# Feed-forward gate and up as seven block products, and layer 1's modulation sums moved to the down projection

## The chip, the core and the metric

The kernel is one program on one NeuronCore of a Trainium2 chip. The metric is the device time of one execution in microseconds (us), lower is better. Five engines work beside each other, each through its own list of instructions in order: TensorE (PE; its weight loads are shown apart as PEld), VectorE (DVE), ScalarE (ACT), GpSimd (POOL) and SyncE (SP). They meet by semaphores: an instruction waits until a counter has reached a value. DMA transfers are issued by SP, ACT or POOL, and count on a semaphore when they have landed.

## The reference, cut to what matters

The program computes two transformer blocks on 512 rows of 1024 values, in float32. The change touches the feed-forward part of the first block and one side work beside it, the modulation of the second block:

```python
# first_block: h is 512 x 1024, FFN_HIDDEN is 2816
hn = rms_norm(h, norm2_g[layer])
h = h + (jax.nn.silu(hn @ w_gate[layer]) * (hn @ w_up[layer])) @ w_down[layer]
return rms_norm(h, norm_f_g)
...
# second_block: two layers i, six modulation vectors each (N_MOD = 6)
sc = jax.nn.silu(c)
scc = jax.nn.silu(c_ctx)[None]
mod_l = jnp.split((sc @ mod_w[i] + mod_b[i])[:, None, :], N_MOD, axis=-1)
mod_c = jnp.split((scc @ mod_w[i] + mod_b[i])[:, None, :], N_MOD, axis=-1)
h_l = modulate(x, norm_mix[i], mod_l[0], mod_l[1])
h_c = modulate(ctx, norm_mix[i], mod_c[0], mod_c[1])
```

`mod_w` is 1024 x 6144 for each layer. The product with it has two rows only (`sc` for the rows `x`, `scc` for the rows of the context).

## The kernel before, in words

The program is a list of stages. At the end of a stage all engines meet. Two stages matter here.

**feed** is the class `GatedTurned`: gate and up, turned, so that 128 hidden columns stand on the partitions and the 512 rows in the free dimension. The hidden 2816 columns are 11 blocks of 256. Each block is two halves of 128 columns, each half a gate unit and an up unit: 44 units of eight matmuls 128x128 by 128x512, accumulated over the eight parts of the inner 1024 in one PSUM bank (`unit`, line 3081). ACT takes the gate's bank with a silu (line 3116), DVE multiplies the up's bank with it into the result (line 3125). The first half of the columns of units 0 and 1 is done before the stage begins, in the stage before (`begin`). A float32 matmul of the program shows as two MATMUL and two LDWEIGHTS instructions in the trace, here and everywhere below.

Weights come through a ring of six slots of 1 MB each (`Ring`). SP issues the loads in order, and load n waits until the slot of load n-6 is given back, which PE does by a drain after each block (`weights_used`, two slots for a block). A block is 2 MB, so three blocks fit.

**ModSums** works beside feed. It makes `sc @ mod_w` for both layers: six rounds (layer l, third r of the 6144 columns). POOL loads `mod_w` in 48 chunks of 1 MB (128 rows by 2048 columns) into three slots (line 1144). For each chunk DVE makes two steps, one for `sc` and one for `scc`: it multiplies the chunk by a scalar for each partition and adds it to an accumulator 128x2048 (line 1185 for the first chunk of a round, line 1187 for the others), 96 steps in all, spread over 20 places between the units of feed. Behind each round PE sums the accumulator over its partitions (the picks, line 1164), DVE adds the bias (line 1200), PE turns the result (line 1170), and DVE copies it to columns (line 1206). ACT stores some of the rows.

**down** follows: `Together(start, shrink)`. `start` is a `Load` (line 1078): POOL loads `norm_f_g` and the context rows `ctx` and waits until they have landed. `shrink` is a `Linear`: two column blocks of 512 by 22 parts of the inner 2816, in 1 MB pieces of four parts through the same ring. Block 0 is done slot by slot (line 329: 32 matmul instructions for each of its slots 0 to 4, 16 for the last), block 1 by row tiles (line 358, 44 instructions for each of four tiles). DVE adds the residual (line 3429), and a `RowAndTileNorm` behind the last block makes the norm of the context and of the rows; POOL stores raw rows to `rows_away` (lines 662 and 668) as soon as `ctx` is there.

Of the kernel before, what the change touches and what calls it, by code (L numbers as in the profile page):

```python
# [19 lines left out]
ALU = mybir.AluOpType  # L20
# [206 lines left out]
class Ring:  # L227
# [41 lines left out]

    def lend(self, loads):  # L270
# [13 lines left out]
class Linear(Stage):  # L284


    def __init__(self, k, lhs, nk, w, width, tiles, take, owners=None, rows=P, norm=None):
# [12 lines left out]
        self.begun, self.between, self.after = 0, None, None  # L300

    def gpsimd(self, pool, ch):
        if self.stores:
            self.norm.gpsimd(pool)
# [12 lines left out]
    def tensor(self, pe):  # L317
        k, u0 = self.k, 0
        for c0, cn, slots in self.blocks[:-1] if self.norm else self.blocks:
            for si, (k0, kn, n) in enumerate(slots):  # L320
# [16 lines left out]
                else:  # L337
                    k.rg.released(last)
            u0 += len(self.tiles)
# [8 lines left out]
    def last_block(self, pe, u0):  # L348
# [3 lines left out]
        for i, t in enumerate(self.tiles):  # L352
            self.banks.may_fill(pe, u0 + i)
            for k0, kn, n in slots:
# [7 lines left out]
            self.banks.filled(last)  # L362
            for p in self.norm.behind.get(i, ()):
                self.norm.turn(pe, p)
        pe.drain().then_inc(k.weights_used, 1)

    def _take(self, eng, name, ch):
        u = 0
        for c0, cn, _ in self.blocks:
            for i, t in enumerate(self.tiles):  # L370
                if self.banks.owners[u] == name:
                    self.banks.await_full(eng, u)
# [7 lines left out]
    def vector(self, dve, ch):  # L380
        self._take(dve, "dve", ch)
# [3 lines left out]
    def scalar(self, act, ch):  # L385
        self._take(act, "act", ch)
        if self.norm:
            self.norm.scalar(act, ch)

# [211 lines left out]
class RowAndTileNorm:  # L601
# [4 lines left out]
    def __init__(self, k, sets, gain, hn, done, ctx_landed, away, late):  # L606
# [13 lines left out]
    def scalar(self, act, ch):  # L620
# [3 lines left out]
        for i in range(ST):  # L624
            self.done(act, i)
# [480 lines left out]
class ModSums:  # L1106
# [5 lines left out]
    ROUNDS = [(l, r) for l in range(2) for r in range(3)]  # L1112
    HOOKS = 20

    def __init__(self, k, A, dram, bank, slots, acc, biases):
        self.k, self.A, self.dram, self.bank, self.slots, self.acc, self.biases = k, A, dram, bank, slots, acc, biases
        n = len(self.ROUNDS)
        self.last = [next(h for h in range(self.HOOKS) if 16 * i + 15 in self.steps(h)) for i in range(n)]
# [4 lines left out]
        self.stored = k.mods_stored.reserve(16 * 16)  # L1123

    def steps(self, h):
        total = 16 * len(self.ROUNDS)
        return range(h * total // self.HOOKS, (h + 1) * total // self.HOOKS) if h < self.HOOKS else range(0)

    def stores(self, i):

        return (0, 1, 2, 3) if i % 3 else ()
# [4 lines left out]
    def gpsimd(self, pool):  # L1136
        k, A = self.k, self.A
        for n in range(DK * len(self.ROUNDS)):
            i, c = n // DK, n % DK
            l, r = self.ROUNDS[i]  # L1140
# [2530 lines left out]
```

## Time and profile before

| what | us |
|---|---|
| median of 3 runs (lowest, highest) | 2047.57 (2043.98, 2049.14) |
| span of the profiled execution | 2041.3 |
| median less that span | 6.3 |
| PE busy in it | 1919.5 (94% of the span) |
| DVE busy | 1113.7 (55%) |
| ACT busy | 643.1 (32%) |
| POOL busy | 250.0 (12%) |
| stage feed, from its first product on PE to the end of its last DVE instruction | 387.9 to 702.8 |
| stage down, first product to the end | 703.6 to 858.4 |

Of the profiled execution the span is the time that is given; the runs are timed from outside and come to a median of 6.3 us more. The page gives busy time by engine, the span in 40 slices, the DMA queues, the chain that ended last and the costliest groups. PE is busy nearly throughout, but that is an average over stages with different limits: what ends the waits has to be read stage by stage.

### The profile page before, as it was taken

Reading aid. Unit: us, or ns where it says so; the run is one execution under the profiler, and the core shown is the slowest. Engines: PE = TensorE matmul, PEld = TensorE weight load, DVE = VectorE, ACT = ScalarE, POOL = GpSimd, SP = SyncE. Lnnn points to the kernel's source line nnn. Section 1 sums busy time; section 2 is a strip of 40 time slices with the busy share of each in tenths; the row PEclk is TensorE's granted clock in tenths of the full one; section 3 lists DMA queues with packets and bytes.
Section 4 is the critical chain, followed back from the end, with each engine's and each line's share of the span. In section 5 each row is a group of like instructions: output and inputs, shape, how many; then the busy total and the mean of one; then the engine's idle time right before and its main releaser. Section 6 shows DMA issues by size and latency. Waiting matters only on the chain.

```text
span 2041.3 us, 28960 instructions
## 1 busy us (share of the span) xinstructions
PE 1919.5 (94%) x11010; PEld 1050.4 (51%) x11010; DVE 1113.7 (55%) x1860; ACT 643.1 (32%) x1274; POOL 250.0 (12%) x260
## 2 busy tenths in 40 slices
PE   7999999999999999999999999899997999999993
PEld 4544875544444444555655774543335578645330
DVE  2001772387787401257773652667765757457774
ACT  2011661200000000242222650346652656323551
POOL 3000110011111100002200001611102000041101
PEclk9999999999999999999999999999998989999997
DMA  8633101477666421410210102679967020039995
GB/s 264 160 83 124 54 12 42 144 247 260 224 240 245 147 101 41 131 40 12 83 42 1 63 2 84 243 313 340 357 257 260 1 83 2 35 130 371 380 418 197
DMA packets 105559, 318.11 MB, mean 156 GB/s; under 512 B 8967, under 2 KB 42919, under 8 KB 86992
## 3 DMA queue, kind: packets, MB, share of 16 engines
q1 hardware_dynamic: 75008, 184.79, 25.2%
q0 software_dynamic: 25168, 112.53, 15.5%
q10 hardware_dynamic: 5248, 18.94, 2.3%
q8 instruction: 90, 1.47, 0.3%
q14 instruction: 45, 0.37, 0.1%
HBM read 285.72 MB, written 35.76 MB: 157 GB/s over the span
## 4 chain that ended last, share of the span: by engine, by line
PE 74%; issue 8%; DVE 6%; DMA 5%; PEld 5%; PEldq 1%; ACT 1%; POOL 1%; DVEq 0%; ACTq 0%; POOLq 0%; SPq 0%
PE ps L3081 15%; PE ps L2512 7%; PE ps L358 7%; PE ps L1703 6%; PE ps L329 6%; PE ps L833 5%; PE ps L879 4%; PE ps L2882 4%; PE ps L854 4%; PE ps L2533 3%; PE ps L1679 2%; DMA X<-moe_rows,row_token 2%; PEld ps L1426 2%; PE ps L1426 1%; PE ps L2504 1%
## 5 line engine op out<-in xcount | busy, mean ns | idle before, releaser
L3081 PE MATMUL ps<-wide 128*128 128x512 f32 (+1 forms) x736 | 306.5, 575 | 1.9 <-issue 1.7
L3081 PEld LDWEIGHTS ps<-wide 128*128 128x128 f32 x736 | 138.3, 190 | 166.2 <-issue 164.1
L2512 PE MATMUL ps<-wide,X 128*32 x448 | 199.2, 598 | 2.1 <-DVE X L2683 2.1
L2512 PE MATMUL ps<-Z,X 128*32 128x512 f32 x1344 | 199.6, 598 | 0.0
L1703 PE MATMUL ps<-wide 128*128 128x512 f32 (+1 forms) x384 | 148.9, 544 | 0.5 <-issue 0.5
L1187 DVE SCALAR_TENSOR_TENSOR Z<-Z,wide 128x2048 f32<-128x2048 f32 x56 | 131.6, 2350 | 2.8
L833 PE MATMUL ps<-T 64*128 64x256 f32 (+1 forms) x888 | 109.7, 377 | 8.7 <-DVE nm L972 6.8
L1426 PE MATMUL ps<-wide 128*128 128x512 f32 x256 | 113.8, 602 | 2.1 <-issue 1.0
L2512 PEld LDWEIGHTS ps<-wide,X 128*32 128x32 f32 x448 | 47.2, 110 | 125.4 <-issue 125.4
L393 ACT ACTIVATE T<-ps 128x512 f32<-128x512 f32 (+2 forms) x139 | 70.8, 537 | 129.3 <-PE ps L1426 111.5
L904 ACT ACTIVATE T<-T,nm 128x768 f32<-128x768 f32 (+3 forms) x112 | 86.7, 775 | 77.3 <-DVE nm L972 77.3
L1703 PEld LDWEIGHTS ps<-wide 128*128 128x128 f32 x384 | 72.1, 191 | 69.0 <-issue 65.6
L3116 ACT ACTIVATE Z<-ps 128x512 f32<-128x512 f32 x22 | 13.1, 597 | 289.7 <-PE ps L3081 289.7
L3429 DVE TENSOR_TENSOR X<-ps,X 128x512 f32<-128x512 f32 x16 | 11.1, 691 | 171.1 <-PE ps L329 98.5
L2533 PE MATMUL ps<-T,gw 128*32 x328 | 100.7, 592 | 2.3 <-DVE X L2690 1.4
L833 PEld LDWEIGHTS ps<-T 64*128 64x128 f32 x888 | 86.2, 192 | 30.2 <-issue 14.0
L395 DVE COPY T<-ps 128x512 f32<-128x512 f32 (+2 forms) x113 | 69.6, 636 | 58.5 <-PE ps L1426 47.8
L879 PE MATMUL ps<-T,Z 128*64 128x128 f32 x1504 | 98.9, 278 | 0.4 <-ACT wide L920 0.4
L358 PE MATMUL ps<-wide 128*128 128x512 f32 x224 | 97.6, 593 | 0.3
L2533 PE MATMUL ps<-X,gw 128*32 128x512 f32 x208 | 93.5, 592 | 0.0
L2533 PE MATMUL ps<-wide,gw 128*32 128x512 f32 x208 | 93.5, 592 | 0.0
L502 ACT ACTIVATE T<-X 128x1024 f32<-128x1024 f32 x24 | 25.3, 1056 | 199.3 <-DVEq L3470 128.9
(408 smaller groups left out, 3380.9 us busy)
## 6 DMA issues: line engine op xcount, KB each, us to landing
wide<-in_experts SPq DMA_DIRECT2D x64, 1024.0 KB, 9.5
Z<-in_mod_w POOLq DMA_DIRECT2D x32, 1024.0 KB, 5.3
T<-in_experts SPq DMA_DIRECT2D x32, 1024.0 KB, 11.5
X<-in_mod_w POOLq DMA_DIRECT2D x16, 1024.0 KB, 5.5
moe_out<-X ACTq DMA_DIRECT2D x28, 512.0 KB, 8.4
wide<-in_w_gate SPq DMA_DIRECT2D x22, 512.0 KB, 5.4
wide<-in_w_up SPq DMA_DIRECT2D x22, 512.0 KB, 6.5
wide<-in_w_in SPq DMA_DIRECT2D x10, 1024.0 KB, 10.4
```

What stands on the lines that cost most here:

```text
L329: last = pe.matmul(self.banks.bank(u0 + i)[0:self.rows, 0:cn], self.lhs(k0 + c, t), w[:, c, :], start=(k0 + c == 0), stop=(k0 + c == self. ...
L358: last = pe.matmul(self.banks.bank(u0 + i)[:, 0:cn], self.lhs(k0 + c, t), w[:, c, :], start=(k0 + c == 0), stop=(k0 + c == self.nk - 1))
L833: last = pe.matmul(self.S(i, h)[:, at:at + m], q, keys, start=True, stop=True)
L854: last = pe.transpose(self.t.bank(c)[:, b * P:(b + 1) * P], src, k.ident[:, :])
L879: last = pe.matmul(k.ps[64 * h:64 * h + 64, 7, t * P:(t + 1) * P], u["values"][b](h), self.PT[:, j % 2, h, b * P:(b + 1) * P], start=(b * ...
L904: last = act.activation(p, p, ACT.Exp, scale=-1.0, bias=k.nm[:, pi % 2, c:c + 1], accum_out=k.den[:, pi % 2, c:c + 1])
L1187: ins = dve.scalar_tensor_tensor(acc, w, by, acc, ALU.mult, ALU.add)
L1426: last = pe.matmul(self.banks.bank(u), w, k.HT[:, c, 0:SEQ], start=(c == 0), stop=(c == DK - 1))
L1703: last = pe.matmul(self.lin.bank(u)[:, 0:cn], k.HT[:, c, t * P:(t + 1) * P], w[:, c % 4, :], start=(c == 0), stop=(c == DK - 1))
L2512: last = pe.matmul(ps[rows, t % 2, :], mo.xT[:, c, rows], w_rows, start=(c == 0), stop=(c == DK - 1))
L2533: last = pe.matmul(ps[rows, 5 + hf, :], mo.hidT[:, c, rows], w_rows, start=(c == 0), stop=(c == 1))
L3081: last = pe.matmul(self.gu.bank(u)[:, columns], w, self.rhs(c)[:, columns], start=(c == 0), stop=(c == DK - 1))
```

## The change

The class `GatedWinograd` takes the place of `GatedTurned`. A unit is now a 256-column block of gate or of up, 22 units in all, and both the inner 1024 and the 512 rows and the 256 columns are halved: the product of 2x2 blocks by 2x2 blocks is made with seven block products in place of eight (Winograd's form of Strassen's scheme). Each product is four matmuls 128x128 by 128x256. For it DVE makes four sums of weight blocks for each unit (128x512 each, line 3381 of the kernel after), four sums of row blocks once (128x1024 each, line 3384), three sums of results for each unit (128x256 each, line 3406), and one gating multiplication for each 256-column block (128x1024, line 3428). ACT copies the products 1, 5, 6, 7 and 4 out of PSUM, since later products go on in the same bank (line 3351), and makes the silus (lines 3369 and 3371; product 4's copy is a silu for gate). Products 1 and 2 of units 0 and 1 are done before the stage begins.

The row sums live in slots 0 and 1 of the ring (`rg.skip(2)`), so that four slots are left for weights during feed.

`ModSums` takes its rounds as an argument. `FeedMods` does layer 0's three rounds beside feed (48 steps, two slots), `DownMods` layer 1's three rounds beside down, with two rows in its first round and one row in the other two (16, 8 and 8 steps), two slots in runs of 2 KB and hooks in `Linear`. In down, POOL's loads of `mod_w` stand behind `start` and ahead of the stores to `rows_away`.

```diff
 class Linear(Stage):
     def tensor(self, pe):
...
+                if self.side:
+                    self.side.tensor(pe, si)
             u0 += len(self.tiles)
...
     def last_block(self, pe, u0):
...
             self.banks.may_fill(pe, u0 + i)
+            if self.side:
+                self.side.free(pe, i)
...
             self.banks.filled(last)
+            if self.side and i < 2:
+                self.side.tensor(pe, len(slots) + i)
...
     def vector(self, dve, ch):
+        if self.side:
+            self.side.vector(dve, ch)
         self._take(dve, "dve", ch)
...
 class ModSums:
-    ROUNDS = [(l, r) for l in range(2) for r in range(3)]
-    HOOKS = 20
...
+    def rows(self, i):
+        l, r = self.rounds[i]
+        return (0, 1) if l == 0 or r == 0 else (0,)
...
+class FeedMods:
+    LAST = 6
+    def round(self, u):
+        return u // (self.LAST + 1), u % (self.LAST + 1)
...
+    def vector(self, dve, ch, u):
+        i, at = self.round(u)
+        if at == 0 and i:
+            self.sums.columns(dve, i - 1)
+        if i == len(self.sums.rounds):
+            return
+        if at == self.LAST:
+            self.sums.add(dve, i)
+        else:
+            self.sums.sum(dve, ch, i, -(-16 * at // self.LAST), -(-16 * (at + 1) // self.LAST))
...
+class DownMods:
+    def tensor(self, pe, at):
+        if at in (3, 4):
+            self.sums.pick(pe, at - 3)
+        if at in (4, 5):
+            self.sums.turn(pe, at - 4)
+        if at == 6:
+            self.sums.pick(pe, 2)
+        if at == 7:
+            self.sums.turn(pe, 2)
+    def free(self, pe, i):
+        if i:
+            self.sums.all_taken(pe, i - 1)
+    def vector(self, dve, ch):
+        self.sums.sum(dve, ch, 0, 0, 16)
+        self.sums.sum(dve, ch, 1, 0, 8)
+        self.sums.add(dve, 0)
+        self.sums.sum(dve, ch, 2, 0, 4)
+        self.sums.columns(dve, 0)
+        self.sums.add(dve, 1)
+        self.sums.sum(dve, ch, 2, 4, 8)
+        self.sums.columns(dve, 1)
...
+class GatedWinograd(Stage):
+    def product(self, pe, p, u, bank, w, x, first):
+        for c in range(4):
+            ins = pe.matmul(bank, w[:, c, :], x[:, c, :], start=(first and c == 0), stop=(c == 3),
+                            skip_group_check=not first)
+        ins.then_inc(self.k.win.full[p].sem, 1)
...
+    def five(self, pe, u):
+        if u >= 2:
+            self.await_added(pe, "12", u - 2)
+        self.await_sum(pe, u, 0)
+        if u == 0:
+            self.await_tsum(pe, 0)
+        self.product(pe, "5", u, self.bank_e(u), self.sums[:, u % 2, 0], self.tsums[:, 0], True)
+    def six(self, pe, u):
+        self.await_kept(pe, "1", u)
+        self.await_sum(pe, u, 2)
...
+    def three(self, pe, u):
+        self.await_kept(pe, "5", u)
+        self.await_sum(pe, u, 3)
...
+    def seven(self, pe, u):
+        self.await_kept(pe, "6", u)
...
+    def four(self, pe, u):
+        self.await_kept(pe, "7", u)
...
+        if u % 2:
+            first = self.slots[u // 2][0]
+            pe.drain().then_inc(self.k.weights_used, 4 if first % SLOTS == 2 and u > 1 else 2)
     def tensor(self, pe):
...
+            if u >= 2:
+                self.one(pe, u)
+            if u:
+                self.four(pe, u - 1)
+            if u >= 2:
+                self.two(pe, u)
+            self.side.tensor(pe, u)
+            self.five(pe, u)
+            self.six(pe, u)
+            self.three(pe, u)
+            self.seven(pe, u)
+        self.four(pe, self.units - 1)
     def scalar(self, act, ch):
...
+            if u < self.units:
+                self.side.scalar(act, u)
+                if v >= 0:
+                    self.await_added(act, "22", v)
+                self.keep(act, "5", u, self.fives, self.bank_e(u))
+                self.keep(act, "6", u, self.held(u)[:, 1, :], self.bank_a(u))
...
+    def weight_sums(self, dve, u, first=False):
+        k, buf = self.k, self.sums[:, u % 2]
+        if u >= 2:
+            self.await_full(dve, "7", u - 2)
+        if u % 2 == 0:
+            for n in self.slots[u // 2]:
+                k.rg.await_landed(dve, n)
+        self.sum(dve, u, 0, self.weights(u, 0, 1), self.weights(u, 1, 1), ALU.add)
...
     def vector(self, dve, ch):
...
+        for u in range(self.units + 1):
+            v = u - 1
+            if u + 1 < self.units:
+                self.weight_sums(dve, u + 1)
+            if v >= 0:
+                self.await_kept(dve, "5", v)
+                self.await_kept(dve, "7", v)
+                self.add_to(dve, "22", v, 3, self.fives)
+            if v >= 0 and v % 2:
...
+                dve.tensor_tensor(self.out(j), self.gate[:, j % 2, :], self.up, ALU.mult).then_inc(k.win.gated.sem, 1)
+            if u < self.units:
+                self.await_kept(dve, "1", u)
+                self.await_full(dve, "2", u)
+                self.add_to(dve, "11", u, 0, self.bank_c(u))
+                self.side.vector(dve, ch, u)
+                self.await_kept(dve, "6", u)
+                self.await_full(dve, "3", u)
+                self.add_to(dve, "12", u, 1, self.bank_e(u))
```

How the instructions stand on the engines is shown at three places; a row is a line of the kernel, the operation, result and operands by the program's names (`Z`, `wide`, `T`, `HT` are large buffers, `ps` is PSUM), the shape, and how many of them follow each other. The first place is PE in feed, from the first unit on; before:

```order
L3081 MATMUL ps<-wide 128x256 x24
L3081 MATMUL ps<-wide 128x512 x64
L1164 MATMUL ps<-Z,wide 32x512 x8
L3081 MATMUL ps<-wide 128x512 x16
L1170 MATMUL ps<-ident,Z 128x128 x4
```

And after, from the products that are begun early up to the first of unit 1 (a product is four of these):

```order
L3264 MATMUL ps<-wide 128x256 x8
L3264 MATMUL ps<-wide,Z 128x256 x16
L3264 MATMUL ps<-wide 128x256 x4
L3264 MATMUL ps<-wide,Z 128x256 x16
L3264 MATMUL ps<-wide 128x256 x12
```

All matmuls of feed are 256 columns wide now; those that read `Z` (weight sums) stand between those that read weights as they were loaded, and the next unit's products 1 and 2 stand around the last unit's product 4. The second place is DVE in feed, at its start; before, the gating multiplication and steps of the modulation sums alternate:

```order
L3125 TENSOR_TENSOR T<-ps,Z 128x512
L1185 TENSOR_SCALAR Z<-Z,wide 128x2048 x2
L1187 SCALAR_TENSOR_TENSOR Z<-Z,wide 128x2048 x2
L3125 TENSOR_TENSOR T<-ps,Z 128x512
L1187 SCALAR_TENSOR_TENSOR Z<-X,wide,Z 128x2048 x2
```

After, the sums of rows and weights for units 0 and 1 come first, then the first sum of results and the first three steps:

```order
L3384 TENSOR_TENSOR wide<-wide 128x1024
L3381 TENSOR_TENSOR Z<-wide 128x512 x2
L3384 TENSOR_TENSOR wide<-wide 128x1024
L3381 TENSOR_TENSOR Z<-Z,wide 128x512
L3381 TENSOR_TENSOR Z<-wide,Z 128x512
L3384 TENSOR_TENSOR wide<-wide 128x1024 x2
L3381 TENSOR_TENSOR Z<-wide 128x512 x2
L3381 TENSOR_TENSOR Z<-Z,wide 128x512
L3381 TENSOR_TENSOR Z<-wide,Z 128x512
L3406 TENSOR_TENSOR Z<-ps,Z 128x256
L1190 TENSOR_SCALAR Z<-Z,wide 128x2048 x2
L1192 SCALAR_TENSOR_TENSOR Z<-X,wide,Z 128x2048
```

DVE now has work that PE's first products wait for, ahead of everything else. The third place is down; on PE before:

```order
L1170 MATMUL ps<-ident,Z 128x128 x4
L329 MATMUL ps<-wide,T 128x512 x88
L358 MATMUL ps<-wide,T 128x512 x44
L533 MATMUL ps<-ident,Z 128x128 x16
L358 MATMUL ps<-wide,T 128x512 x22
```

and after, with the same matmuls under lines 336 and 369, the picks (line 1206) and the turns (line 1227):

```order
L336 MATMUL ps<-wide,T 128x512 x64
L1206 MATMUL ps<-Z,wide 32x512 x8
L336 MATMUL ps<-wide,T 128x512 x16
L1206 MATMUL ps<-Z,wide 32x512 x4
L1227 MATMUL ps<-ident,Z 128x128 x4
L336 MATMUL ps<-wide,T 128x512 x8
L1227 MATMUL ps<-ident,Z 128x128 x4
L369 MATMUL ps<-wide,T 128x512 x22
L1206 MATMUL ps<-Z,wide 32x512 x4
L369 MATMUL ps<-wide,T 128x512 x22
L1227 MATMUL ps<-ident,Z 128x128 x4
```

Three picks and three turns now stand in the stream, two of each within or right behind block 0. On POOL in down, before:

```order
L1078 DMA Z<-in_norm_f_g 128x1024
L1078 DMA X<-in_ctx 128x2x1024
L662 DMA rows_away<-X 128x2x1024
L668 DMA rows_away<-X 128x1024 x3
```

and after:

```order
L1099 DMA Z<-in_norm_f_g 128x1024
L1099 DMA X<-in_ctx 128x2x1024
L1163 DMA wide<-in_mod_w 128x4x512 x8
L1170 DMA wide<-in_mod_b 2x2x256 x4
L1163 DMA wide<-in_mod_w 128x4x512 x8
```

The 24 loads of `mod_w` (of which two pieces of eight stand here) and their biases have been put between the load of `ctx` and the stores to `rows_away`.

## Rows read from the trace of the kernel before

**Rows 1.** Page, chain that ended last: share of the span by engine.

```profile
PE 74%; issue 8%; DVE 6%; DMA 5%; PEld 5%; PEldq 1%; ACT 1%; POOL 1%; DVEq 0%; ACTq 0%; POOLq 0%; SPq 0%
```

**Rows 2.** Windows in feed and in the two halves of down.

```profile
core 0: us, PE busy (x) PEld busy (x) DVE busy (x) ACT busy (x) POOL busy (x), PEclk, DMA share, GB/s
488.00:588.00 100.00, 99.12 (x259) 42.65 (x258) 79.51 (x49) 4.18 (x7) 13.74 (x24) 1.00 0.71 244
703.50:780.00 76.50, 76.35 (x178) 33.67 (x179) 2.69 (x4) 4.06 (x7) 2.00 (x3) 1.00 0.35 123
780.00:858.00 78.00, 78.00 (x207) 36.44 (x206) 14.42 (x28) 12.30 (x26) 1.63 (x3) 1.00 0.21 69
```

**Rows 3.** Groups within feed, 387.8 to 702: busy, mean ns of one | idle before.

```profile
L3081 PE MATMUL ps<-wide 128*128 128x512 f32 (+1 forms) x704 | 299.2, 584 | 1.5 <-issue 1.3 <-PEq L3559 0.2
L1187 DVE SCALAR_TENSOR_TENSOR Z<-Z,wide 128x2048 f32<-128x2048 f32 x56 | 131.6, 2350 | 2.8
L1164 PE MATMUL ps<-Z,wide 128*32 128x512 f32 x96 | 11.5, 598 | 0.5 <-issue 0.5
L1170 PE MATMUL ps<-ident,Z 128*128 128x128 f32 x20 | 3.2, 280 | 0.3
```

**Rows 4.** Timeline ahead of feed: start, length, engine, group.

```profile
378.73 3.32 PEld L3081 LDWEIGHTS ps<-wide 128*128 128x128 f32 x16 [1.16 <-issue]
378.76 3.69 PE L3081 MATMUL ps<-wide 128*128 128x256 f32 x16 [0.36 <-issue]
```

**Rows 5.** Groups by form, whole span: DVE and ACT operations of the new kinds.

```profile
L3055 DVE TENSOR_TENSOR Z<-T 128x512 f32<-128x512 f32 x8 | 5.5, 692 | 0.3
L3026 DVE TENSOR_TENSOR T<-Z,hgain 128x256 f32<-128x256 f32 x2 | 0.8, 414 | 0.0
L996 DVE TENSOR_TENSOR wide<-ps,wide 128x256 f32<-128x256 f32 x4 | 1.7, 422 | 1.0 <-ACT wide L920 1.0
L3009 DVE TENSOR_TENSOR Z<-Z 128x1024 f32<-128x1024 f32 x6 | 7.3, 1218 | 9.8 <-DMA Z<-moe_out,token_rows 9.8
L2626 ACT ACTIVATE Z<-ps 128x256 f32<-128x256 f32 x28 | 10.7, 381 | 23.1 <-PE ps L2512 23.0
```

**Rows 6.** Timeline later in the program: PE behind a DVE result.

```profile
1152.86 0.69 DVE L996 TENSOR_TENSOR wide<-ps,wide 128x512 f32<-128x512 f32 x1
1153.66 0.20 PEld L863 LDWEIGHTS ps<-ident,T 128*128 128x128 f32 x2 [1.39 <-issue]
```

**Rows 7.** One tile, the chunks of `mod_w` in `Z`: issue to landing.

```profile
DMA to landing us min/median/max: 5.1/5.3/10.3
```

**Rows 8.** One tile, the weights `w_up` in the ring: issue to landing.

```profile
DMA to landing us min/median/max: 4.9/6.5/13.2
```

**Rows 9.** Timeline in feed: POOL behind a DVE step.

```profile
395.73 2.60 DVE L1185 TENSOR_SCALAR Z<-Z,wide 128x2048 f32<-128x2048 f32 x2
398.63 0.53 POOL L1144 DMA_DIRECT2D Z<-in_mod_w  x1 [9.06 <-DVE Z L1185]
```

**Rows 10.** Timeline of down's first 80 us, PE and POOL.

```profile
703.55 11.00 PE L329 MATMUL ps<-wide,T 128*128 128x512 f32 x25 [0.74 <-DVEq L3559]
703.79 0.57 POOL L1078 DMA_DIRECT2D Z<-in_norm_f_g  x1 [32.64 <-DVEq L3559]
704.36 0.73 POOL L1078 DMA_DIRECT2D X<-in_ctx  x1
712.99 0.71 POOL L662 DMA_DIRECT2D rows_away<-X  x1 [7.90 <-DMA X<-in_ctx]
719.53 59.82 PE L329 MATMUL ps<-wide,T 128*128 128x512 f32 x139
```

**Rows 11.** Windows around two idle times of PE later in the program.

```profile
1325.10:1328.40 3.30, 3.30 (x18) 3.30 (x17) 2.85 (x14) 0.00 (x0) 0.00 (x0) 0.50 1.02 432
1544.70:1553.90 9.20, 0.00 (x0) 0.00 (x0) 4.59 (x5) 1.44 (x3) 7.22 (x8) 0.62 0.94 346
1553.90:1560.50 6.60, 4.95 (x12) 3.03 (x13) 4.95 (x7) 1.89 (x5) 0.30 (x2) 0.50 1.03 407
```

More of the change, by code:

```diff
@@ L1106, with __init__ @@
 class ModSums:
[L1112 to L1118 removed]
+    def __init__(self, k, A, dram, rounds, slots, accs, banks, modrow, biases):
+        self.k, self.A, self.dram, self.rounds, self.slots = k, A, dram, rounds, slots
+        self.accs, self.banks, self.modrow, self.biases = accs, banks, modrow, biases
+        n = len(rounds)
         self.landed = [k.mod_landed[s].reserve(16 * len(range(s, n * DK, len(slots)))) for s in range(len(slots))]
@@ L1214, in scalar, with pick @@
-    def scalar(self, act, h):
-        k = self.k
-        for i, last in enumerate(self.last):
-            if h == last + 2 and self.stores(i):
-                l, r = self.ROUNDS[i]
+    def pick(self, pe, i):
+        k, rows = self.k, self.rows(i)
+        pe.wait_ge(k.mods_used.sem, self.used + DK * (i + 1))
+        if i and self.banks[i] == self.banks[i - 1]:
+            pe.wait_ge(k.mods_taken.sem, self.taken + i)
+        for x in rows:
+            for j in range(4):
+                ins = pe.matmul(k.ps[32 * j:32 * j + 32, self.banks[i], :], k.pick[:, x, :], self.accs[i][:, x, 512 * j:512 * j + 512],
+                                start=(x == 0), stop=(x == rows[-1]))
+        ins.then_inc(k.mods_full.sem, 1)
@@ L3072, in __init__ @@
             self.slots.append(s)
-        self.chunks = 2 * len(blocks)
-        self.gu = Banks(k, ["act", "dve"] * self.chunks, 0, 6, turn=4)
-        self.begun = set()
-    def unit(self, pe, u, columns):
-        k, s, half, which = self.k, self.slots[u // 4], u // 2 % 2, u % 2
-        for c in range(DK):
-            w = k.rg.slot(s[c // 4]).rearrange("p (c a n) -> p c a n", c=4, a=2)[:, c % 4, which, half * P:(half + 1) * P]
-            last = pe.matmul(self.gu.bank(u)[:, columns], w, self.rhs(c)[:, columns], start=(c == 0), stop=(c == DK - 1))
-        return last
+        assert all(n % SLOTS >= 2 for s in self.slots for n in s)
@@ new lines, in __init__, with weights @@
+        self.units = 2 * len(blocks)
+        w = k.win
+        n = self.units
+        self.full = {p: w.full[p].reserve(n) for p in w.full}
+        self.kept = {p: w.kept[p].reserve(n) for p in w.kept}
+        self.added = {p: w.added[p].reserve(n) for p in w.added}
+        self.summed, self.tsummed = w.summed.reserve(4 * n), w.tsummed.reserve(4)
+        self.silus, self.gated = w.silus.reserve(len(blocks)), w.gated.reserve(len(blocks))
+    def weights(self, u, kh, ih):
+        n = self.slots[u // 2][kh]
+        return self.k.rg.slot(n).rearrange("p (c a n) -> p c a n", c=4, a=2)[:, :, u % 2, ih * P:(ih + 1) * P]
@@ L3107, in gpsimd @@
-    def gpsimd(self, pool, ch):
-        self.side.gpsimd(pool)
+        for u in range(self.units):
+            if u % 2 == 0 and u:
+                k.rg.await_landed(pe, self.slots[u // 2][0])
+                k.rg.await_landed(pe, self.slots[u // 2][1])
+            if u >= 2:
+                self.one(pe, u)
+            if u:
+                self.four(pe, u - 1)
+            if u >= 2:
+                self.two(pe, u)
+            self.side.tensor(pe, u)
[3 more added lines that the diff above has]
+            self.seven(pe, u)
```

325 lines of the change are left out of this document (222 added, 103 removed).

## Prediction, before the changed kernel was run

> **What bounds the kernel now.** I read the chain that ended last first: PE holds 74% of it [rows 1], so the question in each stage is what PE does there and what it waits for. Then the windows. In feed PE is busy 99.12 of 100 us while DVE is busy 79.51, and in down PE is busy 76.35 of 76.5 and 78.00 of 78.0 us, with DVE at 2.69 and 14.42 [rows 2]. Both stages are set by PE alone, at a granted clock of 1.00. Inside feed the products are 299.2 us, the picks of the modulation sums 11.5 and the turns 3.2; PE's idle time there is some 2 us [rows 3]. So products taken away shorten feed by their whole time, as long as DVE, which had a fifth of feed free, brings its new sums in time; and work put into down costs nothing on DVE itself, only where PE now waits for it.
>
> **Removed products.** A full matmul instruction is spaced by the run of 139 in down: (59.82 - 0.59)/138 = 0.429 us [rows 10]; one of 256 columns by the run of 16 ahead of feed: (3.69 - 0.38)/15 = 0.221, or half of 0.429 = 0.215 [rows 4]. I take 0.215, because 16 short ones start with a latency; 0.221 is the other end. Before, feed's own window holds 672 full and 32 half instructions (704 in rows 3): 672 x 0.429 + 32 x 0.215 = 295.3. After there are 22 units x 7 products x 4 matmuls x 2 = 1232 instructions, of which 32 are done ahead of the stage: 1200 x 0.215 = 257.5. **-37.8** (with 0.221: -30). That the 256-column matmul hides its weight load is seen in rows 4, where 16 loads of 3.32 in all lie within 3.69 of matmuls. The Trainium skill, "TensorE: Matmul & The Clock Gate", Part 3, says that weight loads overlap matmuls in flight only where their row groups differ. By that rule 1200 loads would come on top and the kernel would be far slower; rows 4 show full-array loads overlapped, so it gets no chance.
>
> **Picks and turns.** 96 pick instructions were 11.5 us, 0.12 each; 80 are left, because two rounds of layer 1 have one row: **-1.9**. The turns are the same number. Whether they stand in feed or in down changes nothing, since PE is full in both.
>
> **Start of feed.** DVE must make sums before PE's product 5 of unit 0. A 128x512 sum is 0.69, one of 128x1024 1.22, one of 128x256 0.42 [rows 5]; PE starts about 0.1 after DVE's end (1152.86 + 0.69 = 1153.55, weights at 1153.66 [rows 6]). Before product 5: 1.22 + 0.69 + 0.1 = 2.0 of waiting. Before product 6 DVE has done 1.22 + 0.69 + 0.69 + 1.22 + 0.69 = 4.5, PE 2.0 + 8 x 0.215 = 3.7: 0.8. Product 4 stands right behind product 7 of unit 0, whose result ACT has to copy first (0.38 [rows 5], and some 0.5 to and fro): 0.95. Then product 3 of unit 1 needs ACT's copy of product 5, and this waits until DVE has added unit 0's result 22. That stands behind DVE's sums for units 0, 1 and 2 and three modulation steps, 4.0 of row sums and 8.3 of weight sums with 5 us of steps and the small ones, which ends some 4.4 after PE is there. Sum **+8.2** (4 to 10).
>
> **End of feed.** The last product 4 waits for ACT's copy (0.95), and the last gating multiplication is 1.22 where 0.69 stood: **+1.6**.
>
> **The middle of feed.** A block (two units) is 56 x 2 x 0.215 = 24.0 us of PE. DVE has 8 x 0.69 + 6 x 0.42 + 1.22 + 1 of waits and starts = 10.3, and 4.4 modulation steps for each block on average, 5.3 while a round runs, at 2.37 (2.35 [rows 3] and the gap): 10.4 to 12.6, so 20.7 to 22.9; the worst block has six steps, 24.5. ACT's copies are 10 x 0.38 with silus, far below. So DVE is under PE by a few us per block and lags by 0.5 in the worst; PE has some 3 us of slack at product 3. With four weight slots a block's load begins when PE has given back the block before last, and DVE reads it one unit (12.0 us) earlier than PE does. From the drain, 3.9 into a unit, to DVE's read there are about 8.5; the median landing was 6.5, the longest 13.2 [rows 8]. Some blocks will be a few us late, partly inside the slack: **+2** (0 to 12).
>
> **Down.** POOL's first load of `mod_w` stands behind the landing of `ctx`, which now shares DMA with more `w_down` than before, since more of the ring is free for it: 712.99 - 703.55 = 9.4 [rows 10], and 2 more by choice (0 to 4), so the first issue is at +11.4 after PE's start and the first landing at +17. A load was 5.1 at least and 5.3 in the median [rows 7]. POOL issues 0.30 after DVE's last step on the slot (395.73 + 2.60 = 398.33, POOL at 398.63 [rows 9]). There are two slots where feed had three, so the load is on the path: slot n is read, freed, loaded and read again. With two rows (4.74 of DVE) a pair of chunks takes 4.74 + 0.3 + 5.3 = 10.3, with one row 2.37 + 0.3 + 5.3 = 8.0, where DVE alone would need 9.5 and 4.7. Followed chunk by chunk: round 0 ends at +57.5, round 1 at +89.5, half of round 2, the columns and the add of round 1 at +106.4. PE comes to the first pick behind four slots, 4 x 32 x 0.429 = +54.9: waits 2.7. To the second behind one more, 57.6 + 1.9 + 13.7 = +73.2: waits 16.4. To the turn of round 1 at +98: waits 8.5. The third pick stands behind a tile of 18.9 us and does not wait. **+27.6**. The two rows that could price a load of 1 MB are those of `mod_w` and of `w_up`, 6.5 in the median [rows 8]; by it the waits are 43. I take 5.3, since down moves 123 and then 69 GB/s where feed moved 244 [rows 2]. The load is split in runs of 2 KB rather than 8 KB, which no row prices on POOL's queue. The other bound is a load that is never late, with 6 us of waits (rival B).
>
> What stands behind PE's waits is only PE's own work; DVE does its sums ahead of the residuals, and these have room for it, as PE's last block uses other banks. POOL's stores to `rows_away` now stand behind all loads, about 110 us later, but within the stage or the start of the next. If their cover is gone they cost at the end of the stage about the 8 us that `ctx` took to come; I give that nothing, since POOL ends at about +130 of 180.
>
> **The clock.** After 9.2 us of idle PE the granted clock stood at 0.62 and, for the next 6.6 us, at 0.50; and in 3.3 us elsewhere at 0.50 [rows 11]. 0.50 is 1.2 GHz, half of 2.4. Six us at half clock lose about 3. The two long waits of down and the start of feed could each bring one: **+7** (2 to 12).
>
> **Sum.** -37.8 - 1.9 + 8.2 + 1.6 + 2 + 27.6 + 7 = +6.7, so a span of 2041.3 + 6.7 = 2048.0. The runs' median is 6.3 above the profiled span, so I predict 2047.6 + 6.7 = **2054** for the median. About 0.3% (6 us) is what a measurement of this kernel can tell from no change.
>
> **The rivals.** A is the case above, two waits in down that eat the gain: 2047 to 2068, chance 0.55.
>
> B, faster: the loads of down come in time, and DVE's steps alone set the pace. Then round 0 ends at +55, round 1 at +74, and the waits are 6 with no loss of clock behind them: 6.7 - 21.6 - 5 = -20, **2028**. For it speaks that down leaves the DMA engines idle for two thirds [rows 2], against it that no `mod_w` load took under 5.1 [rows 7]. The two late waits grow by 8 and 4 us for each us of a one-row chunk, which is (2.37 + 0.3 + landing)/2: 4.0 in A. From A the sum comes to zero at a chunk of 3.7 (a landing of 4.7), and a gain shows under about 3.2 (3.7). Chance 0.22, 2022 to 2038.
>
> C, slower still: in feed DVE or the late weights are the bound, because the four slots leave 8.5 us for a load of 6.5 to 13.2 and DVE has 1 to 3 us to spare. With 2 to 3 us in each of 10 blocks on top of A: **2077**, 2068 to 2090. For it speaks the DVE sum, 22.9 of 24.0 while a round runs; against it that the modulation stops in the last unit of each round. Chance 0.15.
>
> D, the loads land a little sooner than any in rows 7, in 4.4 us, as the DMA engines are less busy: a one-row chunk is 3.5, the late waits lose 12 x 0.5 and the first goes, so 20 us of waits, and with 6 for the clock the sum is -2: **2046**, chance 0.08. The Trainium skill, "DMA: Bandwidth & Descriptors", section "Anatomy of one DMA — SWDGE (gpsimd) path", gives for POOL's transfers a fixed 2.0 us and 436 KB more per us, which makes, as an estimate, the same 4.4 us for 1 MB; the fastest here took 5.1 [rows 7], so the trace does not bear it out so far.
>
> **How the numbers follow.** Faster by over 0.3% (below 2041) is B and a little of D: 0.25. Slower (above 2053.7) is half of A and C: 0.45. The rest, 0.30, is within. The range 2028 to 2075 leaves out the lower half of B and the upper half of C. A's own is 2047 to 2068.
>
> **What the profile after would show.** Feed about 280 us long (314.2 - 37.8 - 7.7 of picks and turns + 11.8), with 1200 products at 0.215, PE idle at its start for 8 us and little in the middle; DVE nearly full in it, at over 85%. In down three gaps of PE ahead of the pick of round 0 (3 us), the pick of round 1 (16) and the turn of round 1 (8), each ended by DVE, and DVE in turn waiting for `mod_w`; landings of 5.3 there. PEclk at 0.5 for some us behind the long gaps. Wrong it would be if landings in down are under 4 (then D or B), if they are 6.5 and over (then slower, near 2070), or if PE waits in each block of feed for a weight sum or a landing (C).

## The result, and the profile after

The changed kernel takes 2061.18 us in the median of 4 runs (2057.62 to 2066.03); the kernel before, beside it, 2047.15. The ratio is 1.0074, with a 95% interval of 1.0054 to 1.0094. It is slower, by 14.0 us; the prediction was +6.7 (2054) with a range of 2028 to 2075.

The two windows of the kernel after are feed and down, each from one meeting of the engines to the next. So down here includes the last norm and stores; the table of the kernel before ended it at PE's last product, 858.4, and the meeting behind it is at 868.2:

```profile
core 0: us, PE busy (x) PEld busy (x) DVE busy (x) ACT busy (x) POOL busy (x), PEclk, DMA share, GB/s
391.10:672.60 281.50, 273.51 (x1260) 231.33 (x1260) 206.91 (x227) 52.47 (x133) 19.57 (x36) 0.99 0.49 165
672.60:881.30 208.70, 174.21 (x492) 79.62 (x492) 95.36 (x81) 21.19 (x44) 29.48 (x44) 0.93 0.61 213
```

A second profiled execution of the kernel before, taken with the experiments, has in the same windows:

```profile
391.40:707.20 315.80, 312.68 (x824) 137.61 (x824) 231.50 (x138) 14.42 (x23) 41.87 (x72) 1.00 0.65 227
707.20:872.00 164.80, 162.65 (x448) 75.95 (x448) 22.06 (x41) 21.18 (x43) 4.70 (x8) 1.00 0.31 104
```

Feed became 34.3 us shorter, down 43.9 longer. PE is busy 12 us more in down, but idle for 34 of its 208.7 us, where it was idle for 2; and its granted clock there fell from 1.00 to 0.93. Here is PE's timeline at feed's start and in down, whose first 80 us answer to [rows 10]; the bracket gives the idle time and what ended it:

```profile
393.02 8.83 PE L3264 MATMUL ps<-wide,Z 128*128 128x256 f32 x32 [2.01 <-DVE Z L3381]
402.32 1.99 PE L3264 MATMUL ps<-wide 128*128 128x256 f32 x8 [0.47 <-ACT Z L3351]
410.06 5.41 PE L3264 MATMUL ps<-wide,Z 128*128 128x256 f32 x16 [2.29 <-ACT Z L3351]
...
672.67 55.20 PE L336 MATMUL ps<-wide,T 128*128 128x512 f32 x128 [1.84 <-DVEq L3887]
731.98 3.50 PE L1206 MATMUL ps<-Z,wide 128*32 128x512 f32 x16 [4.11 <-DVE Z L1192]
735.41 14.00 PE L336 MATMUL ps<-wide,T 128*128 128x512 f32 x32
768.18 1.93 PE L1206 MATMUL ps<-Z,wide 128*32 128x512 f32 x8 [18.77 <-DVE Z L1192]
...
785.70 1.12 PE L1227 MATMUL ps<-ident,Z 128*128 128x128 f32 x4 [6.83 <-DVE Z L1219]
...
881.30 1.33 PE L1769 MATMUL ps<-wide 128*32 128x256 f32 x16 [3.92 <-POOLq L3887]
882.91 8.33 PE L1802 MATMUL ps<-wide 128*128 128x512 f32 x16 [0.27 <-issue]
891.08 5.32 PE L1811 MATMUL ps<-T,gw 128*128 128x256 f32 x16
```

The three waits in down, 4.11, 18.77 and 6.83, are 29.7 us. The row of 881.30 is a fourth wait that the prediction had not counted: the next stage's first matmuls wait for POOL's own queue. The brackets of the three waits name DVE, but DVE itself stands behind loads; the chain that ended last shows it (start, length, what):

```profile
673.48 10.83 DMA X<-in_ctx
684.60 0.77 POOL wide L1163
685.37 9.13 DMA wide<-in_mod_w
694.52 2.36 DVE Z L1192
...
732.22 6.70 DMA wide<-in_mod_w
738.94 2.36 DVE Z L1192
741.59 5.46 DMA wide<-in_mod_w
747.07 2.36 DVE Z L1192
749.72 7.52 DMA wide<-in_mod_w
757.26 2.36 DVE Z L1192
...
873.63 3.96 DMA rows_away<-X
877.62 3.64 POOLq L3887
```

From 732 on, in the one-row rounds, each step of 2.36 stands between two loads of 5.5 to 7.5: a load that waits for a slot, then the step that waits for the load. And at the stage's end POOL's drain takes 3.64 us behind the last store. The loads of `mod_w` in down and the waits that answer to [rows 7], as DMA issues (count, size, median us to landing) and as DVE's waits (total, times, longest):

```profile
wide<-in_mod_w POOLq DMA_DIRECT2D x24, 1024.0 KB, 5.9
```

```profile
DVE Z L1192 <- DMA wide<-in_mod_w: 35.8, 18, 4.9
```

Behind the waits the granted clock is low, 0.52 to 0.60, as in [rows 11]: windows of the kernel after, in the columns of the first fence.

```profile
732.00:736.00 4.00, 4.00 (x18) 0.93 (x19) 1.29 (x1) 0.00 (x0) 0.76 (x1) 0.60 1.05 398
768.00:773.00 5.00, 4.82 (x15) 2.03 (x16) 2.21 (x3) 0.00 (x0) 1.51 (x2) 0.53 0.59 197
785.00:790.00 5.00, 4.30 (x9) 2.33 (x10) 2.44 (x3) 0.00 (x0) 0.71 (x1) 0.52 0.77 273
```

### The profile page after: what moved, and what is told of

It reads as the page before. It is cut to its first block, busy times and chain, and to the rows that moved or that the text cites. A ratio compares the mean times of both kernels' runs of the same rounds, so it can differ in the third digit from the quotient of the medians.

```text
span 2064.2 us, 30325 instructions
## 1 busy us (share of the span) xinstructions
PE 1903.7 (92%) x11490; PEld 1155.9 (56%) x11490; DVE 1162.7 (56%) x1990; ACT 681.1 (33%) x1384; POOL 251.8 (12%) x260
## 4 chain that ended last, share of the span: by engine, by line
PE 58%; DMA 9%; DVE 6%; issue 4%; POOL 1%; PEldq 1%; ACT 1%; PEld 0%; POOLq 0%; DVEq 0%; SPq 0%; ACTq 0%
PE ps L3264 12%; PE ps L369 7%; PE ps L2635 7%; PE ps L1826 6%; PE ps L854 3%; PE ps L3005 3%; DMA X<-moe_rows,row_token 3%; DMA wide<-in_mod_w 3%; PE ps L900 3%; PE ps L875 3%; PE ps L2656 2%; PE ps L336 2%; PE ps L1802 2%; DVE Z L1192 2%; PE ps L1086 1%
## 5 line engine op out<-in xcount | busy, mean ns | idle before, releaser
L3264 PE MATMUL ps<-wide,Z 128*128 128x256 f32 x704 | 159.6, 385 | 4.3 <-ACT Z L3351 2.3
L1826 PE MATMUL ps<-wide 128*128 128x512 f32 (+1 forms) x384 | 150.5, 549 | 0.5 <-issue 0.5
L3264 PEld LDWEIGHTS ps<-wide,Z 128*128 128x128 f32 x704 | 135.4, 193 | 26.4 <-issue 4.9
L3264 PE MATMUL ps<-wide 128*128 128x256 f32 x528 | 120.8, 381 | 2.4 <-ACT Z L3351 0.9
L3351 ACT ACTIVATE Z<-ps 128x256 f32<-128x256 f32 x110 | 41.9, 383 | 226.0 <-PE ps L3264 223.3
L1826 PEld LDWEIGHTS ps<-wide 128*128 128x128 f32 x384 | 73.2, 194 | 69.5 <-issue 65.6
L3264 PEld LDWEIGHTS ps<-wide 128*128 128x128 f32 x528 | 99.2, 190 | 20.9 <-issue 6.2
L854 PEld LDWEIGHTS ps<-T 64*128 64x128 f32 x888 | 87.6, 195 | 29.9 <-issue 14.4
```

The source lines that it names most:

```text
L854: last = pe.matmul(self.S(i, h)[:, at:at + m], q, keys, start=True, stop=True)
L1826: last = pe.matmul(self.lin.bank(u)[:, 0:cn], k.HT[:, c, t * P:(t + 1) * P], w[:, c % 4, :], start=(c == 0), stop=(c == DK - 1))
L3264: ins = pe.matmul(bank, w[:, c, :], x[:, c, :], start=(first and c == 0), stop=(c == 3), skip_group_check=not first)
```

## Experiments

Three theories stood at first. The load theory: in down every load waits for one of two slots, so the loads' time paces the sums, and PE waits for these. The steps theory: DVE's own steps and the places of the picks set the pace. The late-start theory: only the late start behind `ctx` counts. The table has the results; feed and down are windows between the meetings of the engines.

| run | median us | ratio to before (95%) | feed | down |
|---|---|---|---|---|
| before, second profile | 2052.61 (one run) | | 315.8 | 164.8 |
| the change | 2061.18 | 1.0074 (1.0054 to 1.0094) | 281.5 | 208.7 |
| e1_quarter | 2023.39 | 0.9881 (0.9865 to 0.9898) | 281.6 | 171.6 |
| e2_four_slots | 2037.46 | 0.9956 (0.9936 to 0.9976) | 281.5 | 184.2 |
| e3_early | 2059.09 | 1.0047 (1.0031 to 1.0064) | 281.6 | 208.0 |
| e4_drain | 2056.40 | 1.0044 (1.0029 to 1.0058) | 281.5 | 204.4 |
| e5_slots_hooks_drain | 2019.66 | 0.9864 (0.9840 to 0.9887) | 281.6 | 174.7 |
| e6_and_start | 2018.81 | 0.9871 (0.9850 to 0.9891) | 277.3 | 172.3 |
| e7_contiguous | 2058.36 | 1.0059 (1.0039 to 1.0079) | 281.6 | 204.2 |
| e8_start | 2054.94 | 1.0044 (1.0024 to 1.0063) | 277.3 | 208.0 |
| e10_all_in_feed | 2051.36 | 1.0017 (1.0002 to 1.0033) | 320.7 | 164.7 |

**e1_quarter: a quarter of the loads and sums in down.**

```diff
-        for n in range(DK * len(self.rounds)):
-            i, c = n // DK, n % DK
+        for n in range(self.dk * len(self.rounds)):   # dk = 2 in down, DK = 8 in feed
+            i, c = n // self.dk, n % self.dk
...
-        self.sums.sum(dve, ch, 0, 0, 16)
-        self.sums.sum(dve, ch, 1, 0, 8)
+        self.sums.sum(dve, ch, 0, 0, 4)
+        self.sums.sum(dve, ch, 1, 0, 2)
```

> Layer 1's modulation sums in down take only the first two of eight chunks of each round (6 loads and 8 steps in place of 24 and 32), so its modulation has other values; picks, turns, stores and their places stay. If the loss lies in the waits for these sums (load theory and its rivals in down alike), PE's waits in down go (30 us), with some 6 us of half clock behind them and 1.5 us of POOL's drain: about 2023 us. If the loss lay elsewhere (feed, contention, later stages), it would stay above 2050.

Measured 2023.39, down 171.6: 37 us of down's 44 hang on these sums. Down is still 6.8 above before; picks and turns are 5.9 of it (below, e5). With most of the loss in down gone, what is left is feed's gain. The window of down, in the columns of the first fence:

```profile
671.40:843.00 171.60, 168.31 (x492) 77.63 (x492) 38.81 (x57) 21.17 (x43) 17.38 (x26) 1.00 0.43 149
```

The same 492 matmul instructions keep PE busy for 168.3 us here, at a granted clock of 1.00, and for 174.2 in the change, at 0.93: 5.9 us of the change's down are the low clock behind the waits.

**e2_four_slots: two slots more.**

```diff
-                                     [k.HT[:, 4 * i:4 * i + 4, 0:SEQ] for i in range(2)], accs, [5, 6, 7],
+                                     [k.HT[:, 4 * i:4 * i + 4, 0:SEQ] for i in range(2)]
+                                     + [quarters(k.Z[:, 1024 + 2048 * i:3072 + 2048 * i]) for i in range(2)], accs, [5, 6, 7],
```

> Two more slots for the loads of the modulation weights in down, nothing else. Load theory (with two slots each load is on the path, 5.9 us and more per reuse): then DVE's steps or the queue set the pace, 4.7 us per chunk of two rows and about 2.6 per chunk of one row; PE's three waits shrink from 30 to about 9 us (4, 4 and 1), half clock with them: about 2037 us. Steps theory (DVE's own steps and the places of the picks set the waits): no change, 2061. Late-start theory (only the first load behind the context counts): no change, 2061.

Measured 2037.46. PE's waits in down are now 0.16, 5.33 and 2.74:

```profile
727.15 1.92 PE L1206 MATMUL ps<-Z,wide 128*32 128x512 f32 x16 [0.16 <-DVE Z L1192]
...
748.34 1.93 PE L1206 MATMUL ps<-Z,wide 128*32 128x512 f32 x8 [5.33 <-DVE Z L1192]
...
762.56 0.66 PE L1227 MATMUL ps<-ident,Z 128*128 128x128 f32 x4 [2.74 <-DVE Z L1219]
```

Down is 24.5 us shorter, so the load theory holds and its two rivals, which said 2061, fall. The two slots that were added lie in another buffer, with runs of 8 KB where the first two have 2 KB; e7 below puts both slots there and finds at most a few us, so the number of slots is what counts. The single load got slower meanwhile, 5.9 to 8.8 in the median, with four under way at a time:

```profile
wide<-in_mod_w POOLq DMA_DIRECT2D x12, 1024.0 KB, 8.8
Z<-in_mod_w POOLq DMA_DIRECT2D x12, 1024.0 KB, 8.9
```

So it is not the time of one load alone that counts, but how many are under way in it.

**e3_early: the first two loads ahead of the wait for `ctx`.**

```diff
         for dst, src in self.pairs:
             pool.dma_start(dst, src).then_inc(self.k.small_landed.sem, 16)
+        if self.ahead:
+            self.ahead(pool)      # the first two chunks of round 0
         pool.wait_ge(self.k.small_landed.sem, self.base + 16 * len(self.pairs))
```

> Two slots as in the change, but the first two loads are issued ahead of the wait for the context, about 11 us earlier. Load theory: the wait at the first pick goes (4 us), the second shrinks by the rest of the shift to about 13, the third stays at 7: about 2051 us. Late-start theory: the waits all but go, about 2028. Steps theory: as the load theory within 2 us, so this run does not tell that one apart.

The 2051 of the load theory was missed: 2059.09, and down is 208.0. The loads are issued 10 us earlier, but POOL's timeline shows the first slot free only 17.6 us later:

```profile
672.49 1.54 POOL L1163 DMA_DIRECT2D wide<-in_mod_w  x2
690.10 0.75 POOL L1174 DMA_DIRECT2D wide<-in_mod_w  x1 [16.07 <-DVE Z L1201]
```

In the change it was issued at 684.60 and free at 693.59, which against the stage's start (672.6 there, 670.9 here) is 21.0 and 19.2. The early loads come into a burst of four loads of `w_down` (3.5 MB) and the context, and landed only 14.4 and 17.7 us after their issue, where the change's first two took 6.0 and 9.1. So the shift shrank from 10 to 1.8 us, and the waits stayed at 4.10, 17.11 and 6.88. By the trace the start is late because of that burst, more than because of the order on POOL; no run took the burst away.

**e4_drain: one more drain on POOL, behind its last load.**

```diff
     def gpsimd(self, pool):
         self.sums.gpsimd(pool)
+        pool.drain()
```

> The change as it is, with one more drain on POOL behind its last modulation load in down. If POOL's drain at the end of the stage takes time for each DMA that it issued since the last drain (8 took 0.70 us before, 44 took 3.64 after: 0.083 each), the drain at the end falls to about 0.6 us and the stage ends 3 us sooner: about 2058 us, seen surely only in the trace. If it waits for the last transfers, it stays at 3.6.

Measured 2056.40. The next stage no longer waits for POOL but for ACT, 1.19 us, where the change waited 3.92 for POOL:

```profile
872.65 1.07 PE L1770 MATMUL ps<-wide 128*32 128x256 f32 x16 [1.19 <-ACTq L3888]
874.01 7.11 PE L1803 MATMUL ps<-wide 128*128 128x512 f32 x16 [0.29 <-issue]
880.95 5.32 PE L1812 MATMUL ps<-T,gw 128*128 128x256 f32 x16
```

In the trace of e4 the added drain takes 3.15 us for 38 DMAs, hidden, and the one at the stage's end 0.53 for 6. The rival, that the drain waits for the last transfers, falls: these are the same here. The gain is read from the trace; by the runs the intervals of e4 and the change still overlap, and down, 4.3 us shorter, does not tell the drain apart: the three waits, whose loads e4 did not touch, are 4.3 us shorter too (25.5). In e1, with 26 DMAs in the stage, the drain took 2.17:

```profile
840.81 2.17 POOLq L3888
```

**e5_slots_hooks_drain: e2 and e4 together, and the second pick and two turns later.**

```diff
-        if at in (3, 4):
-            self.sums.pick(pe, at - 3)
-        if at in (4, 5):
-            self.sums.turn(pe, at - 4)
+        if at in (3, 5):
+            self.sums.pick(pe, at // 4)
+        if at in (5, 6):
+            self.sums.turn(pe, at - 5)
```

> Four slots, the drain behind the loads, and on PE the second pick with the first turn one place later (behind the last slot of block 0), the second turn behind tile 0. Load theory, now with DVE's steps as the next limit (4.74 and 2.37 us a chunk): with four slots 5.3 and 2.7 us of waits were left at the second pick and turn because DVE was not done; moved by 6.9 us and more, all waits of PE in down are under 1 us, POOL's drain at the end is 0.6, no half clock in down: 2037 - 8 - 3 - 1 = 2025 us. If something else than DVE's steps ended those waits, they come back at the new places and the time stays at 2034.

Measured 2019.66, faster than the kernel before by 1.4%. Down is 174.7, 9.5 shorter than in e2; the medians of the two differ by more, 17.8, and their two profiled executions by 11.3. The waits left are 0.42 and, not expected, 2.23 at the third pick, which PE now reaches sooner. Its timeline at these two, and the window of down:

```profile
725.17 1.92 PE L1206 MATMUL ps<-Z,wide 128*32 128x512 f32 x16 [0.42 <-DVE Z L1192]
...
771.21 1.06 PE L1206 MATMUL ps<-Z,wide 128*32 128x512 f32 x8 [2.23 <-DVE Z L1192]
```

```profile
669.50:844.20 174.70, 170.00 (x492) 78.41 (x492) 95.05 (x81) 21.19 (x43) 27.91 (x44) 0.99 0.69 255
```

The window has the same 95 us of DVE and the same 44 instructions of POOL as the change, and 34 us less. That DVE's steps are the next limit holds for the two-row round alone: there they follow each other without a load between them. In the one-row rounds loads are still in the chain that ended last, with four slots too, and the wait of 2.23 stands behind the last of these rows (start, length, what):

```profile
746.43 11.17 DMA Z<-in_mod_w
757.63 2.36 DVE Z L1192
...
760.27 8.51 DMA Z<-in_mod_w
768.80 2.36 DVE Z L1192
```

Picks and turns (1.92, 1.06, 0.66, 0.60, 1.06 and 0.60 in its timeline) are 5.9.

**e6_and_start and e8_start: another order at the start of feed**, on top of e5 and of the change.

```diff
+            ends = (0, 1, 4, 8, 11, 14, 16) if i == 0 else [-(-16 * x // self.LAST) for x in range(self.LAST + 1)]
+            self.sums.sum(dve, ch, i, ends[at], ends[at + 1])
...
-            if u + 1 < self.units:
+            if u + 1 < self.units and u != 1:
                 self.weight_sums(dve, u + 1)
...
                 self.add_to(dve, "22", v, 3, self.fives)
+            if u == 1:
+                self.weight_sums(dve, 2)
```

> As the run with slots, later picks and drain, and in feed the modulation steps of round 0 begin with 0 in unit 0 and 1 in unit 1 (in place of 3 and 3), and the weight sums of unit 2 stand behind the sum for result 22 of unit 0. Feed-start theory (product 3 of unit 1 waits for DVE by 2.4 us, and the clock is at 0.91 for 20 us behind it): 3 to 4 us less, about 2021 us; PE's gap at that product is gone. If DVE is so full that the moved steps make PE wait later in round 0, no gain: 2025.

> The change with the other order at the start of feed alone (steps of round 0 later, sum for result 22 of unit 0 ahead of the weight sums of unit 2). Feed-start theory: PE's gap of 2.7 us at product 3 of unit 1 goes, with the lost clock behind it feed is 3 to 4 us shorter: about 2057. If DVE is full, the wait comes back within round 0: 2061.

Both feeds are 277.3 in place of 281.6: the gap of 2.29 at product 3 of unit 1 is gone, and with it 2 us, most of them half clock behind it. This is read from the traces. By the runs e8 (2054.94, with the change's down) lies below the change, but the intervals of their ratios overlap; between e5 and e6 (2019.66 and 2018.81) the runs do not tell.

**e7_contiguous: the two slots in a buffer with runs of 8 KB.**

```diff
-                                     [k.HT[:, 4 * i:4 * i + 4, 0:SEQ] for i in range(2)], accs, [5, 6, 7],
+                                     [quarters(k.Z[:, 1024 + 2048 * i:3072 + 2048 * i]) for i in range(2)], accs, [5, 6, 7],
```

> The change with its two slots in another buffer, where a row of a slot is one run of 8 KB in place of four runs of 2 KB. If the short runs make the loads slow (5.9 us in the median, 5.5 at least, where feed's loads in one run took 5.0 to 5.3), landings fall by about 0.5 us and PE's waits by 12 x 0.25 + 1 = 4 us: about 2057. If the loads are slower because of w_down's loads beside them, nothing changes: 2061.

The median landing fell from 5.9 to 5.3, the waits to 4.02, 14.43 and 5.66, down to 204.2:

```profile
Z<-in_mod_w POOLq DMA_DIRECT2D x24, 1024.0 KB, 5.3
```

That is as expected, but inconclusive for the time: e4 and e8, which leave these loads as they were, had waits of 25.5 and 27.8 (4.09, 15.23, 6.13 and 5.46, 14.78, 7.51) where the change had 29.7. The landing is shown to be shorter; how much of the waits it is worth beyond scatter is not shown.

**e10_all_in_feed: the new products with all six rounds beside feed.**

```diff
-    LAST = 6
+    PICK = (4, 8, 12, 16, 18, 20)
...
+            if begin[i] <= u < h:
+                self.sums.sum(dve, ch, i, 4 * (u - begin[i]), 4 * (u - begin[i]) + 4)
...
-        feed_mods = FeedMods(ModSums(k, A, scratch["mods"], [(0, r) for r in range(3)], ...
+        feed_mods = FeedMods(ModSums(k, A, scratch["mods"], [(l, r) for l in range(2) for r in range(3)], ...
```

> The new products, but all six rounds of modulation sums beside feed (rounds of 16, 16, 16, 16, 8 and 8 steps, four steps in each unit), none in down. DVE then has about 5.2 + 4 x 2.37 = 14.7 us in each unit of 12 us of PE, and the one-row rounds load four chunks of at least 4 us in a unit. If DVE bounds feed then (the rival C of the prediction, made sure): feed 326 us in place of 281.6, down 165 as before: about 2060 us, and PE waits in every unit. If DVE's steps still found room in feed: feed about 290, 2025 us, and the move to down would have been for nothing.

Measured 2051.36. Feed is 320.7, 39 us longer than without layer 1's rounds, although PE has only 5.9 us of picks and turns more to do; PE waits 11 times for a copy by ACT, whose queue in turn waits for DVE's sums:

```profile
392.00:712.70 320.70, 288.16 (x1304) 236.84 (x1304) 276.26 (x268) 52.90 (x133) 39.16 (x72) 0.96 0.64 224
```

```profile
PE ps L3255 <- ACT Z L3342: 25.2, 11, 7.5
```

It cost less than expected (326), but the whole gain of the products is gone. DVE is at 86% of feed, and this is an average over two parts; the second fence has DVE's waits for `mod_w` in feed:

```profile
400.00:540.00 140.00, 130.64 (x600) 108.26 (x599) 135.57 (x127) 24.88 (x62) 15.21 (x28) 0.98 0.65 223
540.00:700.00 160.00, 141.05 (x640) 114.99 (x639) 130.01 (x127) 24.70 (x64) 22.88 (x42) 0.95 0.69 239
```

```profile
DVE Z L1192 <- DMA X<-in_mod_w: 14.0, 9, 2.7
DVE Z L1192 <- DMA Z<-in_mod_w: 9.3, 4, 3.3
```

In the first part, with two-row rounds, DVE is busy 97% of the time and PE waits for it, as in rival C of the prediction. In the one-row rounds, from about 615 on, DVE waits for loads of `mod_w`: 20 of the 23 us in these two rows lie behind 600, and so do 18 of PE's 33 us of idle time. These rounds go through two slots here too. So e10 shows that all six rounds beside feed with two slots cost the gain; how much of that four slots would give back, and so whether the steps had to leave feed, no run shows.

**e9_before: the kernel before once more.**

> The kernel before once more, for the scatter between profiled executions. From the end of down to the end of the program the first profile had 1172.6 us, all nine kernels with the new feed 1174.5 to 1182.4, though nothing is changed there. If that is scatter, this one may lie anywhere in 1172 to 1182; if the change leaves something behind that costs 4 us later, it is again near 1172.6. Feed should be 315.8 and down 164.7 within 0.5, if stages before and in the change scatter less than the rest.

Feed and down came out as in the first profile (315.8; 164.8 and 164.7), but from the end of down to the last meeting of the engines it took 1178.3 where the first had 1172.6. So the rest differs by 6 us between two executions of one kernel, and a single profile of the whole span does not tell 4 us.

## Why the prediction came out as it did

The direction and the mechanism were right: waits in down for the modulation sums, paced by loads through two slots, eat the gain of feed. The size was too small by 7 us.

**Feed.** By the prediction's terms feed falls by 33.7, or 31.7 with 2 us of its clock; measured 34.3. That the sum came so near is in part luck: PE's busy time fell by 39.2 where the terms say 43.5, and its idle time rose by 4.9 where they say 11.8. The products follow each other at 0.216 in steady rows, as predicted (0.215), but half clock at the start and a stop of about 0.4 us in each block add to their time. At the start the waits were 2.01, 0.47 and 2.29, in sum 4.8 where 8.2 were predicted: product 6 did not wait, and DVE was nearer than I made it. The half clock behind them, 2 us, was there (e8). The weight loads of the 256-column matmuls stayed hidden, as in [rows 4]: PEld is busy 231 us beside them. In the middle, 420 to 670 us, PE is idle for about 1.5 us in 250, so the four weight slots and DVE's load did no harm, and rival C did not come about. DVE was to be at over 85% in feed; it is busy 206.9 of 281.5 us, 74%.

**Down.** Its parts, by the load theory that e2 bears out: waits of 29.7 (predicted 27.6; 4.11, 18.77 and 6.83 where 2.7, 16.4 and 8.5 were predicted), 5.9 of picks and turns that left feed, 2.7 of POOL's drain (0); of the 43.9 some 5.6 are left, and the half clock (5) is 5.9 by PE's busy time (e1). The first landing was at +18 (17). The landing of 5.9 in place of 5.3 goes with the runs of 2 KB (e7), for which I had no row; the value that I took was the nearest row.

**The step that failed** is "POOL's stores to `rows_away` ... I give that nothing, since POOL ends at about +130 of 180". The last load was issued at +122, near that. But the last store waits for DVE's last rows and is among the last things in down, at +201 of 209, as it was before (863.34 of 868.2); and POOL's drain behind it takes longer the more DMAs POOL has issued in the stage: 3.64 us for 44 in place of 0.70 for 8. In feed the same drain, 5.9 us for 72 DMAs, lay under PE's work; moved to a stage where POOL is last, it is on the path.

**The sum.** Feed and down are +9.6 in the traces, where the terms say +6.7 (-31.7 and +38.4); the runs say +14.0 with an interval of 11 to 19. Of the 4.4 us between trace and runs, 1.5 are seen right behind down: from the first matmul behind the drain to the next line the change takes 9.78 us (881.30 to 891.08), e4 8.30 (872.65 to 880.95) for the same matmuls, at a granted clock of 0.83 and 1.00 in the first 10 us. So the drain's wait costs half clock too, and all in all some 4 us. The rest of the program is unchanged in code. From the end of down to the last meeting of the engines it took 1173.6 to 1182.4 in the traces of the ten kernels with the new feed, and 1172.6 and 1178.3 in the two executions before. The change, e3, e4 and e8, which have the change's loads in down as they are, have the four longest (1179.8 to 1182.4), the other six at most 1176.5. With one trace for each, and 6 us between two executions of one kernel, whether more than those 1.5 us come from the change stays open. What I called the time around the span (6.3) was mostly the scatter of that one execution: the changed kernel's profiled run took 2066.03 for a span of 2064.2, so 1.8 lie around it. The +6.7 started from the right median all the same.

**Rival B** (DVE's steps alone set the pace, 2028) is nearest to e2, 2037.46 with waits of 8.2 where it said 6; but with four slots too (e2, e5, e6) loads stand in the chain of the one-row rounds, so the steps alone did not set the pace. **Rival D** asked for landings of 4.4. Of the loads in down none was under 5.4 in the change, nor under 5.0 in e7. The 4.4 us that the prediction estimated from the Trainium skill, "DMA: Bandwidth & Descriptors", "Anatomy of one DMA — SWDGE (gpsimd) path", were not reached by any load of `mod_w` in down in these two runs.

## What to carry to other kernels

Before work is moved under another stage, count the loads that it keeps under way at a time, and not only the time of its arithmetic: with two slots and a load longer than a step, each load of the one-row rounds was on the path, and two more slots gave back 24 us of 2061 here. Place the instruction that consumes a result behind the time at which the slowest engine can have it; later places cut the 8.2 us of waits that were left to 2.7 (e5). And what an engine's queue has carried counts at the end of a stage in which that engine is among the last.

## What the runs showed of the hardware

POOL's drain takes about 0.083 us for each DMA that POOL has issued since its last drain: 0.70 us for 8, 2.17 for 26, 2.99 for 36, 3.15 for 38, 3.64 for 44 and 5.93 for 72, in feed and down of these kernels. The figure is read from these two stages alone: in the first stage of the change the drain behind 36 DMAs took 9.7 us, so the count is not all that sets it. A drain put earlier, where POOL has time, takes it off the path (e4).

Two loads issued 10 us earlier, into a burst of 3.5 MB, landed 14.4 and 17.7 us after their issue and helped by 1.8 us (e3). Loads of 1 MB in runs of 2 KB from POOL landed in 5.9 us in the median, in one run of 8 KB for each row in 5.3 (e7).
